# Half-width small float32 matmuls and a new order of the token, GLU and head parts in a one-layer hybrid decoder on one core

**Trace summary.** The page is one execution under the profiler, slowest core; times in us unless marked ns, Lnnn a source line. Parts: engine busy times, 40 slices in busy tenths (PEclk is TensorE's granted clock), DMA queues, the critical chain, the costliest instruction groups (busy, mean ns, idle before and its releaser), DMA issues.

```text
span 618.3 us, 10036 instructions
## 1 busy us (share of the span) xinstructions
PE 587.4 (95%) x3559; PEld 499.7 (81%) x3559; DVE 510.2 (83%) x757; ACT 427.8 (69%) x638; POOL 39.0 (6%) x64
## 2 busy tenths in 40 slices
PE   2899999999989899999999999999999999999787
PEld 2888888889989899788788877888788877888675
DVE  4999957688897565758999989998999989999842
ACT  6559777747876934385877787777977778777551
POOL 6002122000011100030000000000000000000000
PEclk9899999999999999999999999999999999999999
DMA  9995424233423466532799999999999999999101
GB/s 241 301 345 183 128 95 137 74 131 124 132 91 135 136 195 237 183 136 69 263 327 353 380 351 312 356 367 359 340 308 346 393 363 316 328 369 366 51 0 69
DMA packets 55429, 145.13 MB, mean 235 GB/s; under 512 B 10049, under 2 KB 10658, under 8 KB 55394
## 3 DMA queue, kind: packets, MB, share of 16 engines
q1 hardware_dynamic: 55050, 144.49, 67.2%
q0 software_dynamic: 288, 0.17, 0.4%
q10 hardware_dynamic: 56, 0.01, 0.0%
HBM read 143.60 MB, written 1.05 MB: 234 GB/s over the span
## 4 chain that ended last, share of the span: by engine, by line
PE 77%; DVE 8%; ACT 7%; issue 5%; DMA 1%; SPq 1%; POOL 0%; ACTq 0%; DVEq 0%
PE pj L1436 18%; PE pj L1438 17%; PE pj L1437 17%; PE sc L1436 4%; PE sc L1438 4%; PE sc L1437 4%; ACT whi L544 2%; DVE wlo L873 2%; PE tp L1858 1%; PE sc L1582 1%; PE ov L1601 1%; PE sc L1573 1%; PE pj L1802 1%; DVE al L900 1%; ACT ee L736 1%
## 5 line engine op out<-in xcount | busy, mean ns | idle before, releaser
L873 DVE TENSOR_TENSOR wlo<-raw,whi 128x2048 fp32r<-128x2048 f32 x134 | 304.8, 2286 | 28.9 <-ACT whi L544 28.6
L544 ACT ACTIVATE whi<-raw 128x2048 fp32r<-128x2048 f32 x134 | 256.2, 1916 | 36.7 <-PE pj L1438 16.5
L1436 PE MATMUL pj<-whi,hgh 128*128 128x512 f32 x256 | 103.5, 404 | 0.0
L1438 PE MATMUL pj<-whi,hgl 128*128 128x512 f32 x256 | 101.2, 395 | 0.0
L1437 PE MATMUL pj<-wlo,hgh 128*128 128x512 f32 x256 | 101.0, 394 | 0.0
L1436 PE MATMUL pj<-whi,ah 128*128 128x512 f32 x160 | 64.6, 404 | 2.1 <-DVE al L900 2.1
L1438 PE MATMUL pj<-whi,al 128*128 128x512 f32 x160 | 63.2, 395 | 0.0
L1437 PE MATMUL pj<-wlo,ah 128*128 128x512 f32 x160 | 63.1, 394 | 0.0
L1438 PEld LDWEIGHTS pj<-whi,hgl 128*128 128x128 f32 x256 | 48.2, 188 | 11.3
L1436 PEld LDWEIGHTS pj<-whi,hgh 128*128 128x128 f32 x256 | 48.5, 190 | 10.3 <-DVE hgl L912 0.5
L1437 PEld LDWEIGHTS pj<-wlo,hgh 128*128 128x128 f32 x256 | 48.3, 189 | 10.0
(11 more groups left out here) (327 smaller groups left out, 1019.5 us busy)
## 6 DMA issues: line engine op xcount, KB each, us to landing
raw<-in_w_exp_gate_dram SPq DMA_DIRECT2D x64, 512.0 KB, 4.6
raw<-in_w_exp_up_dram SPq DMA_DIRECT2D x64, 512.0 KB, 6.0
raw<-in_w_exp_down_dram SPq DMA_DIRECT2D x64, 512.0 KB, 5.3
raw<-in_w_in_dram SPq DMA_DIRECT2D x44, 512.0 KB, 4.9
raw<-in_w_attn_up_dram SPq DMA_DIRECT2D x8, 512.0 KB, 4.5
raw<-in_w_out_dram SPq DMA_DIRECT2D x8, 512.0 KB, 4.8
raw<-in_w_ple_gate_dram SPq DMA_DIRECT2D x8, 512.0 KB, 5.4
raw<-in_w_ssm_up_dram SPq DMA_DIRECT2D x4, 512.0 KB, 4.4
```

What stands on the lines that cost most here:

```text
L544: e.activation(whi[:, i % NSPL, :], raw[:, i % NRAW, :], ACT.Copy).then_inc(hi_done, 1)
L873: w.tensor_tensor(wlo[:, i % NRAW, :], raw[:, i % NRAW, :], whi[:, i % NSPL, :].bitcast(F32), ALU.subtract).then_inc(lo_done, 1)
L1436: m.matmul(o, lh, rh, start=start, stop=False, skip_group_check=True)
L1438: return m.matmul(o, ll, rh, start=False, stop=stop, skip_group_check=True)
```

**Old kernel.**

| what | value |
|---|---|
| time, median of 3 runs | 622.82 us (621.32 to 623.1) |
| the profiled execution, its own time | 620.02 us |
| its span | 618.3 us |
| TensorE (PE) busy | 587.4 us, 95% |
| weight loads (PEld) busy | 499.7 us, 81% |
| VectorE (DVE) busy | 510.2 us, 83% |
| ScalarE (ACT) busy | 427.8 us, 69% |
| mean granted clock of TensorE | 0.997 of full speed |
| mean DMA rate | 235 GB/s |
| TensorE's share of the chain that ended last | 77% |

**Task.**

```python
h = rms_norm(x, attn_norm_g);  q, k, v, u, g = split(h @ w_in)
# branch A: diagonal complex state-space scan over u, in 32 groups of 16 channels, 64 states each
y_s = Re(C s) + D u;  z = gelu(y_s);  z = z * sigmoid(z @ w_glu + b_glu);  y_ssm = z @ w_ssm_up
# branch B: 8 heads, each with two causal softmaxes of head size 64
w = softmax(q1 k1) - lam * softmax(q2 k2);  o = rms_norm(w @ v, subln_g) * 0.2;  y_att = o @ w_attn_up
x = x + (sigmoid(g_A) * y_att + sigmoid(g_B) * y_ssm) @ w_out
# MoE: 4 groups of 8 experts (1024 -> 256 -> 1024); a token goes to one group, two experts in it
logits = t @ w_router;  out += (silu(t @ w_g) * (t @ w_u) * w_n) @ w_d     # for each expert
x = x + out
x = x + sigmoid(rms_norm(x, ple_norm_g) @ w_ple_gate) * (p @ w_ple)
```

**Patch.** Four things are done:

1. In `chunk_inputs`, `chunk_outputs` and `logits` each plain float32 matmul with 128 columns of weights becomes two with 64 each, which write the two halves of the output's partitions. In `scores` the number of matmuls stays, but they alternate between the two row halves of the array.
2. In the MoE the transposes of the last expert's activations go into the middle of the down product of the expert before it. ScalarE takes the next block's tokens, and then the last expert's activations, ahead of its weight split there; VectorE likewise, and two of its low splits stand later, one of them at the start of the next block (for the last block, behind the last transposed chunks).
3. In the attention loop, the split of `z` for the last GLU piece's successor goes ahead of the weight split on both engines, and the evacuation of the gate columns (`g_evac`) goes behind the parts of the head's output.
4. Behind the loop, the scatter multiplies all high parts before the low parts, each waiting only for what it reads, and the last gate product starts after each pair of transposed chunks rather than after four.

```diff
--- before.py
+++ after.py
@@ -78,6 +78,7 @@
 
 G_U, G_Q, G_K, G_V, G_G, G_GLU, G_UP, G_AT, G_WO, G_PLE = 0, 1, 3, 5, (7, 8, 9, 11), 10, 12, 14, 16, 18
 
+HALVES = (slice(0, 64), slice(64, P))
 C_BG, C_LR, C_LI, C_BGLU, C_D, C_SUB, C_QG, C_KG, C_LS = 0, 16, 32, 48, 52, 56, 57, 58, 64
 
 
@@ -719,14 +720,20 @@
 
 
             for j in range(HEADS + 2):
-                split_hi(P_G + j + AHEAD)
+                if j == HEADS:
+                    act.wait_ge(z_done, 2)
+                    e.activation(zh[:], y[:], ACT.Copy).then_inc(z_hi, 1)
+                else:
+                    split_hi(P_G + j + AHEAD)
                 if j == 0:
                     ysb_evac(1)
                 if 1 <= j <= HEADS:
                     act.wait_ge(wt_pe, j)
                     e.activation(wT[:], tp[:, 0:384], ACT.Copy).then_inc(wt_done, 1)
-                if j in (4, HEADS):
-                    act.wait_ge(z_done, 1 if j == 4 else 2)
+                if j == HEADS:
+                    split_hi(P_G + j + AHEAD)
+                if j == 4:
+                    act.wait_ge(z_done, 1)
                     e.activation(zh[:], y[:], ACT.Copy).then_inc(z_hi, 1)
                 if j < HEADS:
                     act.wait_ge(max_done, j + 1)
@@ -736,8 +743,6 @@
                             ins = e.activation(ee[:, m, k0:k1], sm[:, m, k0:k1], ACT.Exp, scale=SCALE,
                                                bias=att[:, 4 + i:5 + i], accum_out=att[:, 8 + i:9 + i])
                     ins.then_inc(e_done, 1)
-                if j in (1, 3, 5, 8):
-                    g_evac(j // 2 if j < 8 else 3)
                 if 1 <= j <= HEADS:
                     act.wait_ge(o_full, j)
                     if j >= 2:
@@ -749,6 +754,8 @@
                     act.wait_ge(ot_pe, j - 1)
                     e.activation(oh[:, j - 2, :].rearrange("p (t n) -> p t n", t=T), sc[:, :, 3 * P:], ACT.Copy,
                                  scale=subg[:, 0:1]).then_inc(oh_done, 1)
+                if j in (1, 3, 5, 8):
+                    g_evac(j // 2 if j < 8 else 3)
                 if j == 2:
 
                     act.wait_ge(gelu_in, 2)
@@ -795,13 +802,15 @@
             full(act, G_PLE)
             e.activation(pp[:, 1, :], pj[:, (G_PLE + 1) % 2, :], ACT.Copy).then_inc(pj_read[(G_PLE + 1) % 2], 1)
 
-            def half_hi(h, b):
+            def half_hi(h, b, used=None):
+                if used is not None:
+                    act.wait_ge(piece_used, used)
                 c = slice(KC // 2 * h, KC // 2 * h + KC // 2)
                 e.activation(hgh[:, c], block_tokens(h, b), ACT.Copy).then_inc(m_hgh, 1)
 
             def tokens_hi(b):
                 for h in range(2):
-                    half_hi(h, b)
+                    half_hi(h, b, (b - 1) * PER_BLOCK + N_PRE + PER_BLOCK - 2)
             for c in range(KC):
                 act.wait_ge(m_gat, c + 1)
                 e.activation(hga[:, c, 0:SLOTS].rearrange("p (q s) -> p q s", q=2), gather_bank(c), ACT.Copy,
@@ -824,6 +833,9 @@
                 for i, (kind, x, h) in enumerate(MOE):
                     if kind == "g" and h == 1 and x >= 1:
                         act_hi(x - 1)
+                    if kind == "d" and x == NE - 2:
+                        tokens_hi(b + 1)
+                        act_hi(NE - 1)
                     split_hi(N_PRE + i + AHEAD, b)
                     if i == 4:
 
@@ -837,10 +849,6 @@
                         e.activation(sg[:], pj[:, 0, 512 * (x % 2):512 * (x % 2) + FF], ACT.Sigmoid,
                                      scale=wc[:, NE:NE + 1])\
                             .then_inc(m_sig, 1)
-                    if kind == "d" and x == NE - 2:
-                        act_hi(NE - 1)
-
-                        tokens_hi(b + 1)
                 for q in range(2):
                     if q == 0:
                         act.wait_ge(y_first, b + 1)
@@ -900,7 +908,7 @@
                         ins = w.scalar_tensor_tensor(
                             out=al[:, c, :], in0=bank[:, q * S:q * S + S], scalar=gains[:, gain, c:c + 1],
                             in1=ah[:, c, :].bitcast(F32), op0=ALU.mult, op1=ALU.subtract)
-                    if k % 2:
+                    if base or k % 2:
                         ins.then_inc(done[k // 2], 1)
             chunks_lo(0, xt_banks0, 0, pj_read)
 
@@ -1170,11 +1178,14 @@
                     w.tensor_scalar(att[:, 4:8], att[:, 0:4], -SCALE, None, ALU.mult).then_inc(max_done, 1)
                 if j == 1:
                     y_evac(1)
-                split_lo(P_G + j + AHEAD)
+                if j < HEADS:
+                    split_lo(P_G + j + AHEAD)
                 if j in (4, HEADS):
 
                     dve.wait_ge(z_hi, 1 if j == 4 else 2)
                     tt_(zl[:], y[:], zh[:].bitcast(F32), ALU.subtract).then_inc(z_lo, 1)
+                if j >= HEADS:
+                    split_lo(P_G + j + AHEAD)
                 if j < HEADS:
                     dve.wait_ge(e_done, j + 1)
                     if j == 0:
@@ -1365,7 +1376,6 @@
             split_lo(P_WO + 3 + AHEAD)
             dve.wait_ge(hg_end, 1)
             half_lo(1, 0, 0)
-            split_lo(P_PLE + AHEAD)
 
 
             nb = dve.value_load(plan[0:1, 0:1], min_val=NG, max_val=NG + 1)
@@ -1378,11 +1388,14 @@
                 def tokens_added(t, base, pair=1):
                     dve.wait_ge(m_sc, base + (t + 1))
                     tt_(x1[:, t, :], x1[:, t, :], pj[:, pair, :], ALU.add).then_inc(m_add, 1)
+                split_lo(N_PRE - 1 + AHEAD, b)
                 for i, (kind, x, h) in enumerate(MOE):
                     if kind == "g" and h == 1 and x >= 1:
                         act_lo(x - 1)
                     if kind == "d" and x == NE - 2:
+                        tokens_lo(b * 2 + 2, b + 1)
                         act_lo(NE - 1)
+                        split_lo(N_PRE + i - 1 + AHEAD, b)
                     if i in (2, 4):
 
                         tokens_added(i // 2 - 1, b * T)
@@ -1403,21 +1416,14 @@
                                                op0=ALU.mult, op1=ALU.mult).then_inc(moe_step, 1)
                         dve.wait_ge(moe_step, b * NE + (x + 1))
                         tt_(ac[:, x % 2, :], a1[:], gu[:, FF:2 * FF], ALU.mult).then_inc(m_act, 1)
-                    if last:
-
-                        split_lo(N_PRE + i + AHEAD, b)
-                    if kind == "d" and x == NE - 2:
-                        tokens_lo(b * 2 + 2, b + 1)
                 for q in range(2):
                     dve.wait_ge(m_yh, b * 2 + (q + 3))
                     tt_(yl[:, 512 * q:512 * q + 512], sc[:, q, :], yh[:, 512 * q:512 * q + 512].bitcast(F32),
                         ALU.subtract).then_inc(m_yl, 1)
-                split_lo(N_PRE + PER_BLOCK - 1 + AHEAD, b)
             for t in range(T):
                 tokens_added(t, nb * T, t)
-
-
             chunks_lo(10, xt_banks, 2, [al_done, al_done])
+            split_lo(N_PRE + 2, nb)
             split_lo(N_PRE + 3, nb)
             for n, (i, t, c0, c1) in enumerate(OUTS):
                 dve.wait_ge(pl_sig, n + 1)
@@ -1468,11 +1474,13 @@
                     ins.then_inc(piece_used, 1)
                 return ins
 
-            def by_token(o, i, t, part, b=0):
+            def by_token(o, i, t, part, low=None):
 
                 wh, wl = split(i)
                 for c in range(4):
                     cg = 4 * part[0] + c
+                    if low is not None and c % 2 == 0:
+                        pe.wait_ge(al_done, low + c // 2)
                     ins = mm3(o, ah[:, cg, t * P:t * P + P], al[:, cg, t * P:t * P + P], wh[:, c, :], wl[:, c, :],
                                 start=(part[0] == 0 and c == 0), stop=(part[0] == part[1] - 1 and c == 3))
                 return ins
@@ -1570,7 +1578,9 @@
                 for r in range(2):
                     for jj in range(4):
                         c0 = 256 * r + NCH * jj
-                        ins = m.matmul(sc[:, 1, c0:c0 + NCH], bt[:, r, jj, :], u4[:, k, jj, :], start=True, stop=True)
+                        for q in HALVES:
+                            ins = m.matmul(sc[q, 1, c0:c0 + NCH], bt[:, r, jj, q], u4[:, k, jj, :], start=True,
+                                           stop=True)
                 ins.then_inc(bu_full, 1)
 
             def chunk_kernels(k):
@@ -1594,13 +1604,16 @@
                     pe.wait_ge(ysb_done, 1)
                 for jj in range(4):
                     c0 = 256 * (k % 2) + NCH * jj
-                    m.matmul(ov[:, c0:c0 + NCH], tm[:, jj, :], u4[:, k, jj, :], start=True, stop=False,
-                             skip_group_check=True)
+                    for q in HALVES:
+                        m.matmul(ov[q, c0:c0 + NCH], tm[:, jj, q], u4[:, k, jj, :], start=True, stop=False,
+                                 skip_group_check=True)
                     for r in range(2):
                         x0 = 256 * r + NCH * jj
```

(41 more changed lines are left out.)

**After the run.** The edit saved 1.5% of the run time.

The changed kernel takes 612.25 us (median of 4 runs, 609.8 to 613.68) where the kernel before takes 622.07 us. The ratio is 0.985, with a 95% interval from 0.9818 to 0.9883: 9.8 us faster. The profiled execution took 609.8 us, with a span of 608.1 us (618.3 before).

The account below looks back on a forecast made before the run. TensorE was taken to bound the kernel (95% busy, 77% of the chain of waits). Gains of 11, 4 and 2 us sum to 17, less 3 for running into VectorE and ScalarE: 609 us, between 603 and 614.5 us.

Parts of the forecast that it names:

- the half-width matmuls: Chunk inputs, chunk outputs and logits: two halves cost 0.06 us against 0.11; with 1 us from the scores, together 11 us.
- waits that the new order takes away: Attention and MoE: stops ahead of z (2.0 us), scores (up to 1.7) and in the down product (most of 1.9); counted 4 us.
- the kernel's end: Behind the loop: no 2.28 us split before adding tokens leaves 1.4 us, earlier gate product 0.8 us; that is 2 us.
- TensorE running into the other engines: State-space stage: a faster TensorE runs into VectorE and ScalarE, whose chunk steps stand between the matmuls; 3 us taken off.
- The scores: Attention scores: alternating the row halves may hide weight loads, put at 1 us.
- the two waits of the attention stage: Attention: z split ahead of the weight split removes a 2.0 us stop; head's output ahead of gate columns, up to 1.7.
- The transposes inside the down product: MoE: they remove most of 1.9 us of waits in four blocks, though they wait a little for the activations themselves.
- The rival that the token split ahead of `acl` is a limit: MoE borders, an experiment's theory: cutting VectorE's token split shrinks the 3.63 us gap to about 2.9, 2.5 to 3.5 us faster.
- The way to the other side: MoE block starts wait up to 2.28 us for weight pieces, halves save nothing: about 626 us; slower given 0.02.

**Why the prediction of 609 us held, and which of its steps did not.**

The measured 612.25 us lie inside the range of 603 to 614.5 us, 3 us above the forecast. The forecast was a gain of 14 us: 11 from the half-width matmuls, 4 from waits that the new order takes away, 2 at the kernel's end, less 3 for TensorE running into the other engines. Measured were 9.8 us: 6.5 to 6.8 from the halves, next to nothing from the waits, about 2 at the end. The halves were right in direction but put too high, the end was right, and the waits of the attention and MoE parts were not a gain. Part of the hit is luck: the 3 us were taken off for a reason that did not show, and they made up for most of the 4 us that the waits did not give.

**The main cause: narrow matmuls on alternating column halves.** The 9.8 us come for two thirds from splitting the small float32 matmuls of the state-space chunks and the logits from 128 to 64 weight columns, in alternation. Added to the kernel before by itself this took 6.5 us off (615.55 against 622.05 us); taken out of the changed kernel it left 3.0 us of gain (619.03). The prediction argued from the distance between records: 0.11 us for 128 columns, 0.03 for 64. The runs showed 0.112 and, on average, 0.029. But they also showed a condition that the prediction did not name: with the same 64-column matmuls in an order where neighbours use the same column half, the distance was 0.058 us and the changed kernel took 622.04 us, more than the 619.03 us with whole matmuls. The 0.03 was read from 32 records of the kernel before whose loop already alternates the two halves, so the condition was in the source of the number. A narrow matmul is not cheap by itself (0.058 is about half of 0.112). What pays is that two on different column halves go side by side: in alternation the second starts 0.007 us behind the first and the next pair 0.052 us later. The Trainium skill, "TensorEngine Tiling (Array Packing)", Key Properties, states that different tiles can load weights and multiply in parallel; the 0.007 against 0.058 us between two starts agree. The Trainium skill, "TensorE: Matmul & The Clock Gate", Part 3, The mechanism, has TensorE pull a weight load ahead of running matmuls where the row group does not conflict or the load goes to the background weight buffer. In the traces a load record starts 0.002 us behind a matmul record on the same 128 rows, in both orders of the halves alike, so this overlap is there but is not what the alternation adds.

**The size of the halves.** 11 us were counted with the scores: 8.3 for the chunk inputs and outputs (the small products of the state-space part), 1.6 for the logits, 1 for the scores; the first two at 0.05 us saved on each wide record. The chunk inputs gave 3.0 us (1.82 to 1.08 us, four times), the chunk outputs 4.3 (2.62 to 1.55, four times). Of these 7.2 us only 6.5 reach the first scores, since each narrow group starts about 0.1 us later behind the wide matmuls ahead of it (from the first of 24 to the narrow group 5.78 us where it was 5.66, and eight such places). The Trainium skill, "TensorEngine Tiling (Array Packing)", Key Properties, states too that a change of the tiling mode drains TensorE, and the 0.1 us at each change agree with it; no run separates a drain from another cause. The logits gave 0.85 us of 1.6 (1.70 to 1.49 and 1.70 to 1.06), the first group with a gap of 0.36 us behind it for which the profile names no releaser, and 0.6 us of it are left at the end of the gather.

**The scores.** 1 us was expected from alternating the two row halves of the array. It gave nothing. The timeline of PE in the kernel before:
```profile
146.30 0.50 PE L1659 MATMUL sc<-kT,qT 64*128 64x128 f32 x4
146.63 0.61 PE L1660 MATMUL sc<-kT,qT 64*128 64x256 f32 x4
```
and the changed one, the timeline of PE again:
```profile
139.25 0.93 PE L1672 MATMUL sc<-kT,qT 64*128 64x128 f32 x8
```
From their start to that of what follows, both take 0.86 us. The traces show why nothing changed. The program of the kernel before gives both matmuls of one row half first, but the four records with 128 moving columns, two of each half, all start ahead of the four with 256. They start in pairs, most of them 0.014 us apart (in two of the eight heads up to 0.043), with 0.1 to 0.2 us between the pairs. In the changed kernel they start in the same pairs, most of them 0.007 us apart. So the two row halves already went side by side; what put them in this order, the runs do not show.

**The step that failed: waits counted as gains.** The prediction took the two waits of the attention stage, 2.0 us ahead of the product on z (the activations of the state-space branch) and up to 1.7 us ahead of the scores, as time that comes free. With both edits undone in the changed kernel the time was the same (611.61 us). The waits did go, all but 0.4 us, but TensorE was not what set the end of this stage. In the changed kernel ScalarE does z first and idles for it, as the timeline of ACT shows:
```profile
197.44 1.06 ACT L725 ACTIVATE zh<-y 128x1024 fp32r<-128x1024 f32 x1 [1.29 <-DVE y L920]
198.40 0.47 ACT L732 ACTIVATE wT<-tp 128x384 f32<-128x384 f32 x1
198.77 1.90 ACT L545 ACTIVATE whi<-raw 128x2048 fp32r<-128x2048 f32 x1
...
203.04 1.92 ACT L765 ACTIVATE gT<-gT 128x2048 f32<-128x2048 f32 x1
204.87 1.89 ACT L766 ACTIVATE gT<-gT 128x2048 f32<-128x2048 f32 x1
206.66 1.90 ACT L545 ACTIVATE whi<-raw 128x2048 fp32r<-128x2048 f32 x1
```
VectorE waits for that last high part; the timeline of DVE in the changed kernel:
```profile
208.59 2.29 DVE L881 TENSOR_TENSOR wlo<-raw,whi 128x2048 fp32r<-128x2048 f32 x1 [4.12 <-ACT whi L545]
210.80 0.48 DVE L1208 SCALAR_TENSOR_TENSOR ol<-sc,subg,oh 128x256 fp32r<-128x256 f32 x1
211.20 2.28 DVE L881 TENSOR_TENSOR wlo<-raw,whi 128x2048 fp32r<-128x2048 f32 x1
213.40 1.21 DVE L920 TENSOR_TENSOR gT<-gT,pj 128x1024 f32<-128x1024 f32 x1
```
The timeline of PE there, between the product on z and the attention output product:
```profile
211.42 0.28 PE L1444 MATMUL pj<-zh,wlo 128*128 128x256 f32 x1
214.71 0.36 PE L1442 MATMUL pj<-oh,whi 128*128 128x256 f32 x1 [3.01 <-issue]
```
The attention output product needs the PSUM pair that VectorE reads at 213.40 us, and this read stands behind two low splits, which stand behind ScalarE's two sigmoids of 1.9 us. TensorE only chose where to wait: 2.0 us ahead of z, or 3.0 us ahead of that product. The 1.29 us that ScalarE idles for z even lengthen the chain: with z alone put back behind the weight split the product started 1.2 us earlier and the kernel took 610.06 us, though the times alone do not tell this from the 612.25. The later gate columns give about that much back, and the sum is nothing. The deduction of 3 us for TensorE running into VectorE and ScalarE was placed in the state-space stage, where no new wait came up; it was here that TensorE ran into them.

**The MoE blocks.** The transposes inside the down product were to take most of 1.9 us away. They did: no wait for `acl`, the low part of these activations, is left (1.9 us before). But at each block's start the wait for the first transposes grew instead (1.0 us in all before, 2.8 now), and the three borders between blocks gave 0.4 us in all. The timeline of DVE at the first border of the changed kernel:
```profile
352.51 0.42 DVE L920 TENSOR_TENSOR acl<-tp,ach 128x256 fp32r<-128x256 f32 x1
352.85 4.48 DVE L881 TENSOR_TENSOR wlo<-raw,whi 128x2048 fp32r<-128x2048 f32 x2
357.25 1.28 DVE L920 TENSOR_TENSOR yl<-sc,yh 128x512 fp32r<-128x512 f32 x2
358.45 4.48 DVE L881 TENSOR_TENSOR wlo<-raw,whi 128x2048 fp32r<-128x2048 f32 x2
362.85 0.16 DVE L1407 COPY wc<-ov 128x9 f32<-128x9 f32 x1
362.93 2.28 DVE L881 TENSOR_TENSOR wlo<-raw,whi 128x2048 fp32r<-128x2048 f32 x1
365.13 0.47 DVE L1415 SCALAR_TENSOR_TENSOR a<-pj,wc,sg 128x256 f32<-128x256 f32 x1
```
It has no gap from `acl` to the SiLU product `a`; behind `a` comes `ac`, and TensorE transposes at 366.19. Before, the run from one SiLU product to the next over this border took 14.99 us (358.00 to 372.99), now 14.85 (350.28 to 365.13). The rival that the token split ahead of `acl` is a limit fell: with it cut from 512 to 32 columns the kernel took 612.04 us and the border moved nothing. That the 12.6 us of VectorE from `acl` to `a` are the limit is argued from these rows and was not tried.

**The end.** 1.4 us were predicted for the low split that no longer stands ahead of the tokens' addition, and 0.8 for starting the gate product after two transposed chunks. From the end of the last `yl` split (the low part of the block's outputs) to the addition it was 2.1 us and is now 0.6; from the first of the last transposes to the gate product it was 4.4 us and is now 3.6. Less 0.2 us lost ahead of `yl` this makes 2.1 us, and the kernel with the new order and whole matmuls has the same 2.1 us there. The edits of this part were not tried one by one.

**The way to the other side**, a slower kernel, was that splits behind the token parts would make TensorE wait for its pieces at each border, and that the halves would be bound by their loads. The first did not show: at the borders TensorE waits for activations, not for pieces. The second shows when neighbours share their columns.

**What to carry to other kernels.**

Plain float32 matmul records with 128 weight columns and 36 or 64 moving columns came 0.11 us apart here; two with 64 columns on alternating halves took 0.058 together, but only in alternation, so the loop over halves has to be the innermost. In the other order the halves were worse than whole matmuls. A wait of the busiest engine is a gain only if the chain behind it is not set by another: before counting it, follow the next wait's releaser back, here through one PSUM read, two splits and two sigmoids, and see whether it moves as well. And an operation that is put first because its consumer waits can make its own engine idle, here 1.29 us.

**What the runs showed of the hardware.**

- Records of float32 matmuls with 64 weight columns start in pairs on alternating column halves, 0.007 us apart in a pair and 0.058 from pair to pair; on the same half each is 0.058 us behind the one before. With 128 weight columns it is 0.112 us, with 36 and with 64 moving columns.
- The scores, with 64 rows on two row halves, ran in pairs, most of them 0.014 us apart, though the program had the matmuls of one half first; alternating them in the program changed nothing (0.86 us for 8 records both ways).
- A narrow group behind wide matmuls starts about 0.1 us later each time.
- The granted clock of TensorE fell to half for 3.4 us at least once in six of the eight profiled executions, eight times in all (near 17, 203, 218, 223 and 586 us). Each time it fell within the last 0.5 us of a stop of TensorE of 2.0 to 3.0 us or within 1.1 us behind one; but the changed kernel and the one with both attention edits undone had such stops and no fall until behind their last matmul. Each of the later ones cost about 1.5 us, half as much as the whole effect of the new order. The starts of chosen matmuls told the attention edits apart where the medians did not.
